# Turns of the identity matrix in seven of TensorE's waits, and half of the last head folded back ahead of its last product

**Trace summary.** The page is one execution under the profiler, slowest core; times in us unless marked ns, Lnnn a source line. Parts: engine busy times, 40 slices in busy tenths (PEclk is TensorE's granted clock), DMA queues, the critical chain, the costliest instruction groups (busy, mean ns, idle before and its releaser), DMA issues.

```text
span 2273.6 us, 28075 instructions
## 1 busy us (share of the span) xinstructions
PE 2170.1 (95%) x11130; PEld 1849.4 (81%) x11130; DVE 1774.3 (78%) x1498; ACT 1442.6 (63%) x1337; POOL 292.5 (13%) x225
## 2 busy tenths in 40 slices
PE   7999899998991999999999999999999999999997
PEld 7887898887880888888888888888888888888886
DVE  4332789997436788888988888888888888888886
ACT  5222777776321676777777777676776767767674
POOL 3594640000003000000000000000000000000000
PEclk9999999999995999999999999999999999999999
DMA  6120340001328699999999999999999999999993
GB/s 191 56 56 32 67 116 1 1 1 52 115 75 319 248 378 355 405 359 376 377 358 406 356 386 370 353 407 357 389 370 351 407 355 393 370 350 405 356 394 102
DMA packets 174379, 615.02 MB, mean 271 GB/s; under 512 B 47913, under 2 KB 49065, under 8 KB 174121
## 3 DMA queue, kind: packets, MB, share of 16 engines
q1 hardware_dynamic: 169640, 596.45, 68.4%
q0 software_dynamic: 4608, 16.78, 2.8%
HBM read 594.31 MB, written 19.85 MB: 270 GB/s over the span
## 4 chain that ended last, share of the span: by engine, by line
PE 67%; DVE 2%; DMA 0%; issue 0%; POOL 0%; ACT 0%; DVEq 0%; POOLq 0%
PE e_acc L1583 65%; PE e_turn L1542 2%; PE e_turn L1535 1%; DVE e_idxs L1448 1%; DVE e_vals L1447 0%; DVE squares L1449 0%; DMA squares<-hn,e_idx 0%; PE e_turn L1523 0%; POOL out L1390 0%; DVE squares L1487 0%; DVE e_xl L1467 0%; ACT e_xh L1438 0%; DVE squares L1460 0%; PE e_turn L1516 0%; DVE squares L1458 0%
## 5 line engine op out<-in xcount | busy, mean ns | idle before, releaser
L1503 DVE TENSOR_TENSOR e_wl<-e_raw,e_wh 128x2816 fp32r<-128x2816 f32 (+1 forms) x414 | 1133.4, 2751 | 194.6 <-ACT e_wh L1425 190.6
L1425 ACT CAST e_wh<-e_raw 128x2816 fp32r<-128x2816 f32 (+1 forms) x432 | 991.2, 2299 | 289.0 <-PE e_acc L1583 278.8
L1583 PE MATMUL e_acc<-e_wh,e_xh 128*128 128x512 f32 (+1 forms) x1536 | 418.4, 380 | 1.6 <-DVE e_xl L1467 1.4
L1583 PE MATMUL e_acc<-e_wl,e_xh 128*128 128x512 f32 (+1 forms) x1536 | 412.7, 377 | 0.0
L1583 PE MATMUL e_acc<-e_wh,e_xl 128*128 128x512 f32 (+1 forms) x1536 | 410.4, 376 | 0.0
L1583 PEld LDWEIGHTS e_acc<-e_wh,e_xl 128*128 128x128 f32 x1536 | 283.5, 188 | 47.1
L1583 PEld LDWEIGHTS e_acc<-e_wh,e_xh 128*128 128x128 f32 x1536 | 275.7, 188 | 54.9 <-DVE e_wl L1503 9.3
L1583 PEld LDWEIGHTS e_acc<-e_wl,e_xh 128*128 128x128 f32 x1536 | 282.1, 188 | 45.0
L1390 POOL DMA_INDIRECT out<-squares,e_idx x16 | 55.6, 3478 | 1327.0 <-DVE squares L1487 1246.0
L1583 PE MATMUL e_acc<-e_wh,e_hh 128*128 128x512 f32 x704 | 224.5, 400 | 0.0
L1583 PE MATMUL e_acc<-e_wl,e_hh 128*128 128x512 f32 x704 | 218.1, 391 | 0.0
(11 more groups left out here) (172 smaller groups left out, 2532.9 us busy)
## 6 DMA issues: line engine op xcount, KB each, us to landing
e_raw<-in_w_gate SPq DMA_DIRECT2D x128, 1408.0 KB, 10.0
e_raw<-in_w_up SPq DMA_DIRECT2D x128, 1408.0 KB, 11.3
e_raw<-in_w_down SPq DMA_DIRECT2D x176, 1024.0 KB, 6.7
p_w<-in_w_in SPq DMA_DIRECT2D x32, 256.0 KB, 3.8
early<-in_x SPq DMA_DIRECT2D x8, 512.0 KB
a_vh<-vn SPq DMA_DIRECT2D x128, 32.0 KB
proj<-in_x SPq DMA_DIRECT2D x8, 512.0 KB
out<-proj SPq DMA_DIRECT2D x8, 512.0 KB
```

The source lines that it names most:

```text
L1425: nc.scalar.copy(slot(wh[m % SPLIT], n_of(m)), slot(raw[m % RING], n_of(m))).then_inc(hi_ok, 1)
L1503: nc.vector.tensor_tensor(slot(wl[m % SPLIT], n_of(m)), slot(raw[m % RING], n_of(m)), slot(wh[m % SPLIT], n_of(m)).bitcast(F32), ALU.subtr ...
L1583: ins = nc.tensor.matmul(a[:, c, 0:cw], x[:, kt, :], w[m % SPLIT][:, base + c0:base + c0 + cw], start=(start and s == 0), stop=(stop and s ...
```

**Starting point.**

| what | value |
|---|---|
| time, median of three runs | 2273.99 us |
| profiled execution: its own time, and its span | 2275.35 us, 2273.6 us |
| TensorE busy | 2170.1 us (95%) |
| mean granted TensorE clock | 0.978 |
| granted clock in 0 to 20, 220 to 240, 280 to 300, 540 to 560 us | 1.00, 0.74, 0.91, 0.77 |
| granted clock in 660 to 680, 680 to 740, 740 to 760 us | 0.92, 0.50, 0.96 |
| start to start of the mix's matmuls (128x512): 557.41 to 559.97 us, and 561.08 to 566.91 us | 0.43 us, 0.23 us |
| start to start of three expert matmuls: 736.19 to 741.05 us, and 742.66 to 761.22 us | 1.22 us, 0.64 us |
| product with the router: tile 6, from 672.47 us | 1.85 us |
| TensorE's wait before the first scores, start 226.09 us | 4.09 us, ended by VectorE |
| TensorE's wait before the first weighing, start 235.97 us | 1.22 us, ended by the DMA of the values |
| TensorE's wait before the turn of the first gathered rows, start 732.83 us | 10.66 us, ended by the DMA of the gather |
| wait before TensorE's last product of `attend`, start 545.35 us | 1.02 us |

**Task.**

```python
u = rms_norm(x, norm1_g)
proj = u @ w_in                                   # 1024 x 2304
out_a = neighbourhood_attention(qa, ka, va, rpb)  # 8 heads, 8 x 16 window
out_b = gqa_attention(rope(qb), rope(kb), vb)     # 8 heads over 2 key/value heads
mixed = concat(rms_norm(out_a, na_out_g), rms_norm(out_b, gqa_out_g))
x = x + mixed @ w_out
h = rms_norm(x, norm2_g)
affinity = softmax(h @ w_router)                  # 16 experts
gate, idx = top_k(affinity.T, 128)                # each expert picks 128 tokens
y = (silu(h[idx] @ w_gate) * (h[idx] @ w_up)) @ w_down
out = x + scatter_add(idx, y * gate)
```

**Modification.** A helper turns the identity matrix n times into a PSUM tile that nobody reads at that time. It is called at eight places of TensorE's program in front of seven kinds of wait (two calls stand around the passage from `attend` to `mix`, where one wait is meant), with fixed counts from 8 to 60. In `attend`, the first half of the last head's fold is put ahead of the last product.

```diff
+def stay_busy(nc, bank, ident, n):
+    for _ in range(n):
+        nc.tensor.transpose(bank, ident[:], ident[:])
 # project
                     if t == 0:
                         pe.wait_ge(ident_in, 16)
+                        stay_busy(nc, bank[7][:, 0:P], ident, 20)
+                    if t == 1:
+                        stay_busy(nc, bank[7][:, 0:P], ident, 28)
                     pe.wait_ge(x_in[t % XB], 16 * (t // XB + 1))
 # attend
             for piece in PIECES[-1]:
                 load(*piece)
+            stay_busy(nc, turn[0][:, 0:P], ident, 30)
             score(0)
 ...
+            turn_back(2 * NH - 1, 0, SPLIT_BY[2 * NH])
             weigh(NSTEP - 1)
-            for half in range(2):
-                turn_back(2 * NH - 1, half, SPLIT_BY[2 * NH])
+            turn_back(2 * NH - 1, 1, SPLIT_BY[2 * NH])
+            stay_busy(nc, spsum[0][:, 0, 0:P], ident, 8)
 # mix
             pe.wait_ge(small_in, 64)
+            stay_busy(nc, tc[0][:, 0:P], ident, 26)
 ...
             def stage_b_first():
+                stay_busy(nc, tc[0][:, 0:P], ident, 12)
                 pe.wait_ge(lo_a, 2)
 ...
+                if t == NT + 1:
+                    pe.wait_ge(lo_a, 2 * NT)
+                    stay_busy(nc, ta[0][:, 0:P], ident, 18)
                 if 2 <= t <= NT + 1:
                     stage_c(t - 2)
 # experts
             nc.tensor.transpose(turn[0][:, E:2 * E], midx[:], ident[0:E, 0:E]).then_inc(top_turned, 1)
+            stay_busy(nc, acc[1][:, 0, 0:P], ident, 60)
             pe.wait_ge(gathered, 16)
 ...
+            stay_busy(nc, acc[1][:, 0, 0:P], ident, 10)
             pairs(pe, body)
```

**After the run.** New time over old: 0.9977, so close to no change.

The changed kernel took 2270.62 us (median of 13 runs, 2268.01 to 2273.48); the kernel before, run 13 times beside it, 2276.12 us (2272.86 to 2279.19). The ratio is 0.9977 with a 95% interval of 0.9969 to 0.9984: 5.5 us faster by the medians, 5.2 us by the ratio, 3.6 to 7.1 us by its interval. The profiled execution of the change is the slowest of the 13.

The account below looks back on a forecast made before the run. From the experts to the end TensorE was taken to set the pace. Savings of 1.3 (start), 0.3 (scores), 3.0 (mix), 2.4 (last tile) and 2.0 us (experts) sum to 9.0 us: 2265.0 us, 8 times in 10 between 2260.5 and 2270.5.

Parts of the forecast that it names:

- One turn costs 0.1 us at the fast and 0.2 us at the slow level, and the waits hide them: At all the waits: an identity turn costs about 0.1 us at 2.4 GHz, 0.2 us at 1.2 GHz, hidden by the waits.
- The strongest way to slower: At five waits: the clock stays low, turns at 0.2 us overrun by 5.6 us in all, 2279.6 us; slower 0.05.
- Start: Second tile of x: 0.8 us saved on its turns and 0.5 us on its first products, 1.3 us.
- First scores: Ahead of attention's first scores: 30 fast turns fit 4.09 us; a later wait for the values' DMA leaves at most 0.3 us.
- Into the mix: From attention to the mix: turns 0.8 us, nine products at 0.23 instead of 0.43 us 1.8 us, fold 0.4 us; together 3.0 us.
- Last tile: At the last tile: 18 turns fit 2.40 us; eight turns save 0.8 us, the product with the router 1.7 us; 2.4 us.
- Experts: First expert: five groups at 0.64 instead of 1.2 us, and turns, would give 3.4 us; 2.0 us counted, as clock may sag.
- What is won stays won: From the experts to the end: TensorE sets the pace, so what is won stays won; no size of its own.

Follow-up runs that it names:

- run 13: Not a label but part of "run 13 times": the unchanged kernel before, run 13 times beside the changed kernel; median 2276.12 us.

**Why the prediction was wrong: two early terms and the way into the mix were counted too high.**

The forecast was 2265.0 us (2260.5 to 2270.5), 9.0 us less than the 2273.99 us of three runs. Measured were 2270.62 us, just above the range, and 5.5 us less (3.6 to 7.1). The kernel before took 2276.12 us over 13 runs, 2.1 us above the three that the forecast started from; that part of the miss is the starting point (the same sum from there gives 2267.1 us), and the other 3.5 us are the sum of the terms.

The main cause of the gain is TensorE's clock behind three waits: with half of the last head's fold put ahead and the turns at the mix, the last tile and the first expert alone, the kernel was 7.1 us faster (4.3 to 9.8), and with the turns at the start and ahead of the first scores alone its ratio was 1.0001 (0.9992 to 1.0011). Before the change the granted clock was 0.50 from 680 to 740 us, while TensorE had next to nothing to do, and rose only in the fifth of the first expert's groups of three matmuls, the four ahead of it 1.2 us apart instead of 0.64 us; with the turns it was 1.00 from 540 to 680 us, and 1.00 again from 730 us on, ahead of the first expert's rows. The Trainium skill's page "TensorE: Matmul & The Clock Gate", section "Part 1: The HAM clock gate (the "warmup" mystery)", says that the slow level is the default and that activity releases it; the trace agrees, with 0.50 from 700 to 720 us, in the idle choice of tokens, and 1.00 from 730 to 740 us, behind the turns.

**One turn costs 0.1 us at the fast and 0.2 us at the slow level, and the waits hide them.** Right at the late places. 18 turns took 2.16 us and 26 took 3.03 us at the fast level, 0.12 us each, and the first 20 of all, most of them at the slow level, 3.98 us; a wait of at least 0.39 us was left behind the turns at the mix, the last tile and the first expert. The strongest way to slower, turns that stay slow and overrun the waits by 5.6 us (the terms named give 5.5), did not come about.

**Start, 1.3 us, from faster turns and products of the second tile of x.** This step failed on the average. The turns of the second tile fell from 1.97 to 1.09 us, and in two traces with these turns (the second tile at 14.90 and 15.77 us) the projection behind it took 204.6 us instead of 206.0 us, 1.5 us, about the gain that was forecast. But the loads vary: in the profiled execution of the change the second tile came at 17.09 us instead of 14.91 us and all eight tiles were waited for, 8.1 us together, where before only two were, and the projection took 209.4 us. TensorE then waits for x instead. With the turns at the start and ahead of the first scores alone, the second tile's turns were fast and the first products behind them slow all the same, 0.21 us apart instead of 0.12 us. With the turns at the start alone the ratio was 1.0000 (0.9992 to 1.0009): no gain is seen, though this interval alone, from 1.8 us faster to 2.0 us slower, does not exclude 1.3 us. The prediction read the loads of one trace as fixed.

**First scores, 0.3 us at most, since a later wait ends with the DMA of the values.** Right in its reason: the scores started behind 0.83 us of wait at the fast level, and TensorE then waited 1.96 us instead of 1.22 us for the values' DMA. From the first load of attention to the first weighing it took 14.7 to 15.0 us in the four traces with these turns and 15.0 us in the four without. In attention as a whole no gain can be seen: from its start to the first weighing of the eight last heads, eight traces gave 118.1 to 123.7 us, in no order by these turns. That they cost time, which the first pair of traces (118.1 and 119.7 us) seemed to say, is not borne out: the longest attention of all came without them, in a run of 2277.52 us that was the slowest of its kernel.

**Into the mix, 3.0 us: 1.8 us on the first products, 0.8 us on the first tile's turns, 0.4 us from the fold.** Mis-sized; 1.9 us came. The 1.8 us on the first products were right: they ran 0.23 us apart from the second on, and it took 8.5 us instead of 10.3 us to the second tile's turns. The turns and the fold gave 0.1 us together. The second half of the fold waits for VectorE to reduce the last product's sums, wherever the first half stands (0.52 us of wait was left), so from the start of the last product to the end of the fold it took 2.8 us instead of 2.9 us. TensorE's turns were faster, 1.09 us instead of 1.94 us, but the product waited for VectorE, which split two parts of w_out first. VectorE's timeline before:

```profile
553.09 2.48 DVE L1132 SCALAR_TENSOR_TENSOR m_wol<-shared,m_go,m_woh 128x1024 fp32r<-128x1024 f32 x2
555.48 1.28 DVE L1094 TENSOR_TENSOR m_ml<-m_ta,m_mh 128x512 fp32r<-128x512 f32 x2
```

and after:

```profile
560.10 2.48 DVE L1143 SCALAR_TENSOR_TENSOR m_wol<-shared,m_go,m_woh 128x1024 fp32r<-128x1024 f32 x2
562.49 1.28 DVE L1105 TENSOR_TENSOR m_ml<-m_ta,m_mh 128x512 fp32r<-128x512 f32 x2
```

VectorE takes the first tile's low part (`m_ml`) behind the two splits of w_out (`m_wol`), in the order of its program, 2.39 us behind their start in both traces, though the turns ended 1.2 us ahead of it after the change and 0.2 us before. The prediction counted the faster turns in full, although the wait behind them was ended by this low part; the step that it lacks is what VectorE does ahead of it.

**Last tile, 2.4 us, from its turns and its product with the router.** Right in kind (its two parts, 0.8 and 1.7 us, add to 2.5): from the last tile's turns to the turn of its affinities it took 5.2 us instead of 7.2 us, 2.0 us; the product with the router took 2.24 us instead of 3.59 us, not the 1.85 us of tile 6. Over all five traces with these turns it was 4.9 to 5.4 us.

**Experts, 2.0 us, cut from 3.4 us because the clock might sag between the end of the 60 turns and the gather.** Counted too low: 3.2 us between the two traces (6.6 us instead of 9.8 us from the gathered rows' turns to the seventh group of matmuls). TensorE's timeline before:

```profile
732.83 1.97 PE L1523 MATMUL e_turn<-ident_sb,squares 128*128 128x128 f32 x8 [10.66 <-DMA squares<-hn,e_idx]
...
742.66 0.80 PE L1583 MATMUL e_acc<-e_wh,e_xh 128*128 128x512 f32 x3
```

and after, where the turns of the rows started at 735.38 us:

```profile
741.98 0.80 PE L1600 MATMUL e_acc<-e_wh,e_xh 128*128 128x512 f32 x3
```

The wait that was left was 1.23 us, and the clock stood high behind it; with 20 turns instead of 60, 5.66 us were left, the rows were turned at the slow level, and 1.6 us of the gain were gone in that kernel's trace. Without this surplus of 1.2 us the sum would have missed by more: one error hid part of the others.

**What is won stays won, as TensorE sets the pace to the end.** Nothing speaks against it: behind the seventh group of matmuls eight traces took 1527.8 to 1530.9 us, the kernel before longest, so that nothing was given back there beyond this spread.

Sum of what was seen: 0 + 0 + 1.9 + 2.0 + 3.2 = 7.1 us, as much as the kernel without the turns at the start and ahead of the first scores measured, and at the upper end of the interval of the whole change. That the two agree to the tenth is chance, as the interval of the one is 4.3 to 9.8 us. Whether the turns at the start take something back on the average stays open: by the ratios the whole change gained 5.2 us and the change without them 7.1 us, by the medians 5.5 and 5.7 us, and the intervals overlap.

**What to carry to other kernels.**

Work without a result that keeps TensorE's clock up paid here where it fitted into the wait, where it lasted until shortly before the data arrived (1.23 us, against 5.66 us), and where TensorE itself set the pace behind the wait. Before a faster start is counted, follow the wait behind it one step further: if another engine's queue or a load ends it, as in the mix and at the start here, the gain is a longer wait. A term that rests on when a load arrives is worth what it is in several executions, not in one trace.

**What the runs showed of the hardware.**

The start differed from trace to trace by more than the whole effect: over eight traces the second tile came between 14.90 and 17.09 us, TensorE waited two to eight times for x, and the projection ended (first load of attention) between 219.5 and 227.1 us, with no order by the change.

The point at which the clock rises moves from run to run for the same work. Before the change the first products ran 0.28 us each from 18.16 us on, 3.3 us after the second tile's turns began; without the early turns, in another run, only from 21.55 us on, 5.6 us after. TensorE's timeline of that run (the kernel without the turns at the start and ahead of the first scores):

```profile
15.95 1.97 PE L482 MATMUL p_bank<-ident_sb,early 128*128 128x128 f32 x8 [5.26 <-DMA early<-in_x]
...
21.35 0.37 PE L466 MATMUL p_bank<-p_wh,p_xl 128*128 128x256 f32 x1
21.55 0.28 PE L466 MATMUL p_bank<-p_wh,p_xh 128*128 128x256 f32 x1
```

The same page of the Trainium skill, in the same section, says that the transition varies from run to run, by half a microsecond either way in its example; these two runs lie 2.3 us apart, and the runs decide. The level behind a wait varies too: behind the same 20 turns at the start, 4.53 us in both runs, a wait of 1.85 us was followed by eight turns at the slow level (1.97 us) in one, and a wait of 1.94 us by eight at the fast level (1.10 us) in the other. Behind the 28 turns a wait of 3.11 us left the clock high in one run, and one of 3.33 us was followed by fast turns and then slow products in another; no rule is read from these.

In attention the clock fell in each of the eight traces, in some of them several times and not at the same places (0.83 in 240 to 260 us with the change; 0.74 in 220 to 240 us and 0.91 in 280 to 300 us before), and attention's length up to its eight last heads differed by up to 5.6 us. In the second dip before the change, the scores behind a wait of 1.82 us for VectorE's split keys started 0.32 us apart, where 0.18 us is the fast pace. What decides the place was not tried.
